# Moving the two top levels' products to the front of each chunk step in a gated linear recurrence

## The chip, the core and the metric

The kernel runs on one core of one Trainium2 chip. The metric is the device time of one execution in microseconds. The core's engines work side by side, each through its own instruction stream in order, and wait for each other on semaphores: TensorE (PE in the profile, with its weight loads as PEld), VectorE (DVE), ScalarE (ACT), GpSimd (POOL) and SyncE (SP), which issues the weight loads from memory.

## What is computed

The reference runs two blocks of two layers each, in float32, on 512 tokens of width 1024. The first block mixes sliding-window attention, forgetting attention and a state-space layer, and then attends to a memory. The second block (512 tokens and 256 context tokens) mixes neighbourhood attention, a gated linear recurrence in two directions and a short convolution, and then runs 16 experts. The change lies in the recurrence of the second block. For each head, with a the running sum of the log gates:

```
def step(s, xs):
    qc, kc, gc, vc = xs
    a = jnp.cumsum(gc, axis=2)
    diff = a[:, :, :, None, :] - a[:, :, None, :, :]
    decay = jnp.exp(jnp.where(causal[:, :, None], diff, -jnp.inf))
    scores = jnp.sum(qc[:, :, :, None, :] * kc[:, :, None, :, :] * decay, axis=-1)
    o = jnp.einsum('bhts,bhsv->bhtv', scores, vc) + jnp.einsum('bhtk,bhkv->bhtv', qc * jnp.exp(a), s)
    a_last = a[:, :, -1:, :]
    s_new = jnp.exp(a_last[:, :, 0, :, None]) * s + jnp.einsum('bhsk,bhsv->bhkv', kc * jnp.exp(a_last - a), vc)
    return s_new, o
```

The scan runs over the context chunks and then over the latent chunks, once forward and once backward, for 6 heads of width 64. The second layer needs no output for the context.

## The kernel before

The kernel is one program per engine, written by hand with semaphores; weights stream from memory through a ring of eight slots. The recurrence uses chunks of 128 tokens, six in all (two of context), and handles two heads at a time, one on each half of the 128 partitions. That makes six passes a layer (`PASSES`: three head pairs, two directions), each of six chunk steps (`FLOW` gives their order, the context chunks first). In layer 0 all six steps of a pass make products; in layer 1 the two context steps update only the state (`wanted`).

The score matrix of a chunk is built by levels. `LEVELS` are block sizes 64, 32, 16, 8, 4, 2, 1; at each level, pairs of neighbouring blocks of tokens meet, with a decay taken from the edge between them, so that the exponentials stay bounded. Levels 0 and 1 are the top levels: their blocks are whole rectangles, so `top_products` (line 705) makes six small matmuls into banks 6 and 7 (one bank for each head), and ScalarE's `top_out` (line 1232) copies the rectangles to a tile that was zeroed once. Levels 2 to 6 and the diagonal (n from 2 to 7) are the masked levels: `products` (line 726) makes twelve 128x128 matmuls into banks 0 to 3 (three levels a bank), and VectorE copies them under a mask (`copy_predicated`, line 1580).

One chunk step of TensorE is, in order: the products, the state's update (`state`, line 772, also in bank 3), and the outputs of the step before (`outputs`, line 743), which take the tiles that ScalarE and VectorE filled. At the first step of a pass the state comes behind the outputs. Behind the last step `turn_keys` (line 692) transposes the next pass's keys into banks 6 and 7, and ScalarE's `keys_out` (line 1226) empties them. At the first step of the fourth and the sixth pass, sums over each head for the norm are made in banks 6 and 7 as well, and ScalarE reads them in `head_deviations` (line 1218).

`claim(b, freer)` (line 1846) makes TensorE wait, before it writes a bank, until the bank's last reader is done. The claim of banks 6 and 7 in `top_products` waits for `top_ready`, which `top_out` of the step before raises, or for ScalarE's copies of the keys or of the sums. The claims of banks 0 to 3 wait for VectorE's masked copies (`product_done`) or its state update (`state_ready`).

Beside a pass, three engines prepare the next one. GpSimd makes the differences of the levels (lines 483, 492 and 493) and scales the queries of levels 0 to 4 (line 499); ScalarE makes the exponentials (lines 1183, 1190, 1196 and 1205); VectorE scales the query tile (line 1550), after two of the four masked copies of the fifth step, and levels 5 and 6 (line 499) in the sixth. ScalarE's program for a pass's first step is: `top_out`, the pair's result (`pair_out`, third and fifth pass) or `head_deviations` (fourth and sixth), the next pass's key exponentials, and its level 0; then `top_out` of the second step, and so on.

Of the kernel before, what the change touches and what calls it, by code (L numbers as in the profile page):

```python
# [51 lines left out]
def build(nc, names, out):  # L52
# [4 lines left out]
    with ctx:  # L57
# [280 lines left out]
        def level_sets(l):  # L338

            early, late = ring_blocks(l)  # L340
            in_ring = lambda at: ring[:, at:at + ALL]
            return [[in_ring(at) for at in early] + [rstd[:, :]],
                    [h_sb[:, n * ALL:(n + 1) * ALL] for n in range(6)] + [in_ring(late[0])]]
# [157 lines left out]
        def top_blocks(d):  # L501

            for n in range(2):
                m = LEVELS[n]
                for at in range(0, P, 2 * m):
                    yield n, m, at + d * m, at + (1 - d) * m
# [133 lines left out]
        def pe_second(pe, me, claim, freed, all_read, mm, weights, project, project_tokens, quarter_squares, add_quarters, attention, unit):  # L640
# [40 lines left out]
            def hgrn(l):  # L681
# [23 lines left out]
                def top_products(i, c):  # L705

                    for n, m, early, late in top_blocks(PASSES[i][1]):
                        v = level_sets(l)[i % 2][n]
                        for hh in range(2):
                            r, base = slice(hh * HD, hh * HD + HD), c * P  # L710
                            if n == 0:
                                claim(6 + hh, "top", hh)
                            ins = mm(banks[6 + hh][early:early + m, late:late + m],
                                     v[r, base + early:base + early + m], v[r, base + late:base + late + m], True, True)
                    ins.then_inc(top_full, 1)

                def level_product(i, c, hh, n):

                    (p, d), r, cs = PASSES[i], slice(hh * HD, hh * HD + HD), slice(c * P, (c + 1) * P)
                    v = level_sets(l)[i % 2]  # L720
                    a = key_tiles[i % 2] if n >= 6 else v[n]
                    bb = hg_q[:, p, :] if n == 7 else v[n]
                    at = (n - 2) % 3 * P
                    return mm(banks[2 * hh + n // 5][:, at:at + P], a[r, cs], bb[r, cs], True, True)

                def products(i, ci):

                    c, last = FLOW[PASSES[i][1]][ci], ci == N_CH - 1
                    for n in range(2, 8):
                        for hh in range(2):  # L730
                            if n == 2:
                                claim(2 * hh, "product")
                            if n == 5:
                                claim(2 * hh + 1, "product" if hh == 0 or last else "state")
                            ins = level_product(i, c, hh, n)
                            if n in (4, 7) and (last or (hh, n) != (1, 7)):
                                ins.then_inc(full_for_dve, 1)
                    if not last:
                        freed["product"] += 1
                    top_products(i, c)  # L740
                    return freed["product"], freed["top"]

                def outputs(i, ci, made):
# [43 lines left out]
                for i in range(len(PASSES)):  # L787
                    for ci in range(N_CH):
                        if ci == 0:
                            pe.wait_ge(scaled_ready, 6 * l + i + 1)  # L790
                            if i:
                                pe.wait_ge(scaled_by_pool, 5 * l + i)
                        made = products(i, ci) if wanted(l, FLOW[PASSES[i][1]][ci]) else None
                        if 0 < ci < N_CH - 1:
                            state(i, ci)
                        if before:
                            outputs(*before)
                        if ci == 0:
                            state(i, ci)
                            if i in (3, 5):  # L800
                                head_sums()
                        if ci == N_CH - 1 and i + 1 < len(PASSES):
                            keys_by_token[0] = turn_keys(i + 1)
                        before = (i, ci, made) if made else None
# [2114 lines left out]
```

## Time and profile before

| | us |
|---|---|
| three runs: lowest, median, highest | 3472.97, 3478.27, 3478.36 |
| the profiled execution | 3478.32 |
| its span, first to last instruction | 3476.5 |
| TensorE busy, share of the span | 3303.7 (95%) |
| VectorE, ScalarE, GpSimd busy | 1103.0, 972.0, 280.6 |
| mean granted TensorE clock, share of 2.4 GHz | 0.979 |

Times in the profile are counted from the first instruction of the span. Nearly every matmul stands under one helper's line (L1862), so a group is told by its tiles: in the recurrence the masked and the top products read `ring` (even passes, with `rstd` and `const`) or `h_sb` (odd passes), the state reads `work` and `y_sb`, and the outputs read the values (`work`) with the filled tiles (`work`, in odd passes `h_sb` and `ring`). A float32 matmul shows as two records, so the twelve masked products are 24 records and the six top products 12 (form 64x64).

### The profile page before, as it was taken

What the parts mean: (1) busy time and instruction counts of PE and PEld (TensorE: products, weight loads), DVE (VectorE), ACT (ScalarE), POOL (GpSimd) and SP (SyncE); (2) the same over time, 40 slices, a digit from 0 to 9 for tenths busy, and PEclk for the clock granted to TensorE, in tenths of its full rate; (3) what the DMA queues carried; (4) which work ended last, traced back from release to release, by engine and by line L of the source; (5) the groups of instructions that cost most, each with busy time, mean ns of one, the idle gap of its engine ahead of it and who ended that gap; (6) DMA issues with size and microseconds to landing.
All of it is one profiled execution on the core that took longest, in us unless ns stands there. A gap on an engine that the chain in (4) does not pass through costs nothing.

```text
span 3476.5 us, 45670 instructions
## 1 busy us (share of the span) xinstructions
PE 3303.7 (95%) x18910; PEld 1908.0 (55%) x18910; DVE 1103.0 (32%) x2453; ACT 972.0 (28%) x2068; POOL 280.6 (8%) x304
## 2 busy tenths in 40 slices
PE   8999999999999999999999999979999999997999
PEld 4464454875464454775755777533324756763333
DVE  2224451132224461133352456130002344453011
ACT  1344140111335140113232444021113234442110
POOL 0000000110000000110000055010100000340000
PEclk9999999999999999999999999989999999998999
DMA  4221372312221282322101000159993101014997
GB/s 155 97 73 55 103 267 73 122 45 71 73 79 49 73 298 73 122 70 87 41 21 43 19 2 33 61 210 369 356 340 126 44 31 43 1 62 145 391 409 306
DMA packets 120269, 437.67 MB, mean 126 GB/s; under 512 B 13168, under 2 KB 15344, under 8 KB 119424
## 3 DMA queue, kind: packets, MB, share of 16 engines
q1 hardware_dynamic: 113040, 407.45, 32.3%
q0 software_dynamic: 7024, 27.30, 2.3%
q8 instruction: 152, 2.49, 0.3%
q14 instruction: 53, 0.43, 0.0%
HBM read 422.08 MB, written 12.62 MB: 125 GB/s over the span
## 4 chain that ended last, share of the span: by engine, by line
PE 87%; DVE 5%; DMA 4%; ACT 3%; issue 1%; SPq 0%; POOL 0%; DVEq 0%; ACTq 0%; POOLq 0%
PE bank L1862 84%; DMA ring<-in_stream 2%; PE bank L2000 1%; DMA work<-tokens,slot_tok 1%; DMA h_sb<-in_stream 1%; PE bank L910 0%; ACT work L2263 0%; DVE work L2442 0%; DVE work L2444 0%; DVE work L1627 0%; DMA work<-in_stream 0%; PE bank L2103 0%; DVE small L1626 0%; DVE work L2471 0%; ACT y_sb L2223 0%
## 5 line engine op out<-in xcount | busy, mean ns | idle before, releaser
L1862 PE MATMUL bank<-h_sb,ring 128*128 128x512 f32 (+2 forms) x3104 | 1185.7, 539 | 22.5 <-ACT h_sb L1135 10.8
L1862 PEld LDWEIGHTS bank<-h_sb,ring 128*128 128x128 f32 (+1 forms) x3104 | 571.0, 189 | 534.1 <-issue 489.1
L1862 PE MATMUL bank<-y_sb,ring 128*128 128x512 f32 (+1 forms) x1056 | 411.0, 548 | 3.3 <-DVEq L229 3.3
L2223 ACT ACTIVATE work<-bank 128x512 f32<-128x512 f32 (+1 forms) x250 | 124.7, 509 | 709.0 <-PE bank L1862 616.1
L1862 PEld LDWEIGHTS bank<-y_sb,ring 128*128 128x128 f32 x1056 | 199.7, 190 | 207.2 <-issue 197.8
L1862 PE MATMUL bank<-ring,h_sb 128*128 128x128 f32 (+2 forms) x2144 | 284.7, 311 | 1.4 <-ACT work L1298 0.7
L1862 PE MATMUL bank<-work 128*64 128x128 f32 (+7 forms) x1808 | 254.5, 347 | 16.4 <-ACT work L2263 4.7
L1862 PEld LDWEIGHTS bank<-ring,h_sb 128*128 128x128 f32 (+2 forms) x2144 | 232.2, 185 | 43.1 <-issue 39.9
L1862 PE MATMUL bank<-ring,work 128*64 128x512 f32 (+2 forms) x920 | 225.1, 561 | 2.8 <-DMA ring<-in_stream 2.6
L1862 PEld LDWEIGHTS bank<-work 128*64 128x64 f32 (+2 forms) x1808 | 158.6, 163 | 90.2 <-issue 57.9
L1862 PE MATMUL bank<-y_sb,work 128*64 128x128 f32 (+2 forms) x920 | 170.9, 437 | 1.1 <-DMA work<-in_stream 0.6
L2263 ACT ACTIVATE work<-work,small 128x256 f32<-128x256 f32 (+4 forms) x188 | 108.9, 579 | 194.2 <-DVEq L229 194.0
L2223 ACT ACTIVATE y_sb<-bank 128x512 f32<-128x512 f32 (+1 forms) x163 | 87.0, 557 | 202.5 <-PE bank L1862 175.1
L1862 PEld LDWEIGHTS bank<-ring,work 128*64 128x64 f32 (+1 forms) x920 | 63.6, 130 | 104.1 <-issue 104.1
L2234 ACT ACTIVATE h_sb<-x_sb 128x1024 f32<-128x1024 f32 (+1 forms) x56 | 47.6, 895 | 247.2 <-DVEq L229 241.1
L1862 PE MATMUL bank<-work,const 64*128 64x128 f32 (+4 forms) x440 | 101.7, 420 | 6.8 <-DVE h_sb L2616 3.7
L2000 PEld LDWEIGHTS bank<-const,work 128*128 128x128 f32 x576 | 69.0, 141 | 58.3 <-issue 40.0
L1862 PEld LDWEIGHTS bank<-y_sb,work 128*64 128x64 f32 (+1 forms) x920 | 61.7, 133 | 70.6 <-issue 65.8
L1862 PE MATMUL bank<-work,y_sb 128*64 128x64 f32 (+1 forms) x400 | 95.8, 390 | 4.4 <-issue 2.9
L2000 PE MATMUL bank<-const,work 128*128 128x128 f32 x576 | 84.5, 275 | 11.4 <-ACT y_sb L2223 10.7
L1862 PE MATMUL bank<-h_sb,work 128*64 128x128 f32 (+3 forms) x544 | 90.1, 372 | 5.0 <-issue 3.7
L2471 DVE TENSOR_SCALAR work<-work,small 128x256 f32<-128x256 f32 (+4 forms) x220 | 82.8, 419 | 4.0 <-DVE small L2468 0.2
(322 smaller groups left out, 3464.1 us busy)
## 6 DMA issues: line engine op xcount, KB each, us to landing
ring<-in_stream SPq DMA_DIRECT2D x578, 512.0 KB, 4.7
y_sb<-in_stream SPq DMA_DIRECT2D x110, 512.0 KB, 8.2
h_sb<-in_stream SPq DMA_DIRECT2D x40, 512.0 KB, 14.9
work<-in_stream SPq DMA_DIRECT2D x20, 512.0 KB, 15.5
work<-in_bias SPq DMA_DIRECT2D x2, 2688.0 KB, 10.2
tokens<-work POOLq DMA_DIRECT2D x10, 512.0 KB, 5.1
work<-forget POOLq DMA_DIRECT2D x2, 1536.0 KB, 7.0
x_sb<-in_xT SPq DMA_DIRECT2D x4, 512.0 KB, 6.2
```

The source lines that it names most:

```text
L1862: return nc.tensor.matmul(o, a, b, start=first, stop=last, skip_group_check=True)
L2000: ins = nc.tensor.transpose(banks[b][:, j * P:(j + 1) * P], scores_in(i - 1, s)[:, kb * P:(kb + 1) * P], ident)
L2223: me.link(A(o, i, func, **kw), freed_by_act, wait=False)
L2234: me.link(A(dst[:, k:k + 2, :], src[:, k:k + 2, :], ACT.Square), squares_ready, wait=False)
L2263: me.link(A(at, banks[s][:, 0:u["nk"]] if raw else at, ACT.Exp, bias=nmax[:, j:j + 1], scale=1.0 if raw else -1.0, accum_out=rsum[:, j:j + ...
L2471: me.link(V.tensor_scalar(p, p, r[:, s:s + 1], None, ALU.mult), prob_ready, wait=False)
```

## The change

In each chunk step that makes products, the top products are issued ahead of the masked levels' products instead of behind them. Nothing else is edited.

```
 def products(i, ci):

     c, last = FLOW[PASSES[i][1]][ci], ci == N_CH - 1
+    top_products(i, c)
     for n in range(2, 8):
         for hh in range(2):
             if n == 2:
...
                 ins.then_inc(full_for_dve, 1)
     if not last:
         freed["product"] += 1
-    top_products(i, c)
     return freed["product"], freed["top"]
```

## Rows read from the trace of the kernel before

**Rows 1.** Windows: stretch; busy us of PE, PEld, DVE, ACT, POOL; PEclk, DMA.
```profile
2017.00:2171.00 154.00, 144.45 (x2155) 117.79 (x2153) 101.81 (x194) 80.95 (x216) 95.95 (x97) 0.96 0.05 19
2998.00:3109.00 111.00, 104.68 (x1499) 84.13 (x1500) 70.94 (x146) 58.80 (x172) 67.46 (x95) 0.94 0.07 26
```

**Rows 2.** Timeline of TensorE, one chunk step of layer 0: start us, us, operation.
```profile
2029.53 1.16 PE L1862 MATMUL bank<-ring 64*128 64x128 f32 x16
2030.52 0.39 PE L1862 MATMUL bank<-rstd,const 64*128 64x128 f32 x4
2030.74 0.39 PE L1862 MATMUL bank<-work,const 64*128 64x128 f32 x4
2031.06 0.53 PE L1862 MATMUL bank<-ring 64*64 64x64 f32 x12
2031.52 0.34 PE L1862 MATMUL bank<-work,y_sb 128*64 128x64 f32 x4
```

**Rows 3.** Timeline of TensorE, five waits; in brackets idle us and releaser.
```profile
2040.44 1.00 PE L1862 MATMUL bank<-ring 64*128 64x128 f32 x3 [2.68 <-DVE work L1580]
...
2067.59 1.00 PE L1862 MATMUL bank<-h_sb 64*128 64x128 f32 x3 [1.29 <-DVE h_sb L1580]
...
2097.10 1.16 PE L1862 MATMUL bank<-h_sb 64*128 64x128 f32 x16 [1.88 <-DVE ring L499]
...
2111.03 1.00 PE L1862 MATMUL bank<-h_sb 64*128 64x128 f32 x3 [1.15 <-DVE h_sb L1580]
...
3013.22 1.00 PE L1862 MATMUL bank<-ring 64*128 64x128 f32 x3 [1.22 <-DVE work L1580]
```

**Rows 4.** Windows after these waits; the third number from the right is PEclk.
```profile
2041.00:2048.00 7.00, 6.93 (x58) 5.54 (x60) 2.90 (x7) 1.46 (x5) 2.00 (x3) 0.54 0.01 2
2068.00:2073.00 5.00, 4.86 (x49) 3.72 (x48) 3.04 (x7) 0.70 (x3) 0.15 (x1) 0.66 0.01 3
2098.00:2103.00 5.00, 5.00 (x70) 3.72 (x68) 2.21 (x5) 1.91 (x6) 2.23 (x3) 1.00 0.00 0
2112.00:2117.00 5.00, 5.00 (x60) 4.05 (x58) 1.90 (x5) 2.38 (x6) 5.00 (x7) 0.66 0.02 3
3014.00:3021.00 7.00, 7.00 (x60) 5.27 (x62) 2.45 (x6) 2.29 (x9) 2.23 (x4) 0.53 0.01 2
```

**Rows 5.** Timelines of ScalarE and TensorE, layer 0, third pass.
```profile
2076.68 0.87 ACT L1214 ACTIVATE acc_o<-bank 128x512 f32<-128x512 f32 x2 [0.76 <-PE bank L1862]
...
2080.82 0.59 ACT L1242 ACTIVATE work<-bank 64x128 f32<-64x128 f32 x3
...
2081.54 0.53 PE L1862 MATMUL bank<-ring 64*64 64x64 f32 x12
```

**Rows 6.** The same, layer 0's fourth pass, layer 1's third and fourth.
```profile
2106.02 0.75 ACT L1242 ACTIVATE ring<-bank 64x128 f32<-64x128 f32 x3
...
2106.83 0.53 PE L1862 MATMUL bank<-h_sb 64*64 64x64 f32 x12
...
3044.20 0.53 PE L1862 MATMUL bank<-ring 64*64 64x64 f32 x12 [0.28 <-ACT work L1242]
...
3062.05 0.75 ACT L1242 ACTIVATE ring<-bank 64x128 f32<-64x128 f32 x3
...
3063.22 0.53 PE L1862 MATMUL bank<-h_sb 64*64 64x64 f32 x12
```

**Rows 7.** The same, layer 0, start of the fifth pass.
```profile
2124.13 0.87 ACT L2223 ACTIVATE y_sb<-bank 128x512 f32<-128x512 f32 x2 [1.20 <-PE bank L698]
...
2124.24 1.16 PE L1862 MATMUL bank<-ring 64*128 64x128 f32 x16
```

**Rows 8.** Timelines of VectorE and GpSimd, layer 0, passes one to three.
```profile
2035.17 4.73 DVE L1550 TENSOR_TENSOR ring<-ring,work 128x768 f32<-128x768 f32 x1
...
2053.23 1.01 POOL L499 TENSOR_TENSOR ring<-ring,work 128x384 f32<-128x384 f32 x1 [2.32 <-ACT ring L1205]
...
2089.30 1.02 DVE L1550 TENSOR_TENSOR ring<-ring,work 128x768 f32<-128x768 f32 x1
```

More of the change, by code:

```diff
@@ L728, in products @@
                     c, last = FLOW[PASSES[i][1]][ci], ci == N_CH - 1
+                    top_products(i, c)
                     for n in range(2, 8):
@@ L739, in products @@
                         freed["product"] += 1
-                    top_products(i, c)
                     return freed["product"], freed["top"]
```

## The prediction

> **What bounds the kernel now.** I read the page first (TensorE busy nearly all of the span), then the chain of waits (TensorE throughout), so a change matters only by the TensorE time that it adds or frees. The change touches the recurrence alone, so the next view is the busy time by engine in its two stretches: 144.45 us of 154 in layer 0 and 104.68 of 111 in layer 1, with VectorE, ScalarE and GpSimd each under two thirds busy [rows 1]. The reader is to see that TensorE is the bound and that only some 16 us in both stretches are not matmuls.
>
> Next, the timeline of TensorE in one undisturbed chunk step [rows 2]: twelve masked products from 2029.53 to 2031.06 (1.53 us), then the top products to 2031.52 (0.46 us), then the state. The top products write banks 6 and 7, and they wait for ScalarE's copy of the tops of the step before; the masked products write banks 0 to 3 and wait for VectorE. Today ScalarE therefore has the 1.53 us of masked products as grace beyond the start of the step.
>
> Last, the waits of TensorE: the five longest for VectorE are 2.68, 1.29, 1.88, 1.15 and 1.22 us [rows 3]. What they cost is more than their length: in the stretches after them the granted clock is 0.54, 0.66, 1.00, 0.66 and 0.53 of 2.4 GHz, a mixture of its two levels 2.4 and 1.2 GHz [rows 4]. Lost there: 7 us x 0.46 = 3.2, 5 x 0.34 = 1.7, nothing, 1.7 and 7 x 0.47 = 3.3 us. Before each fall the engine had stood idle for over a microsecond; a wait of 1.88 us was once not followed by one.
>
> **The change, part by part.** No instruction is added or removed, no DMA moves, and SP's queue is not passed. In 60 chunk steps (36 in layer 0; 24 in layer 1, where the two context chunks make no products) the six top matmuls go ahead of the twelve masked ones. Three things shift: the wait for ScalarE moves 1.53 us forward, the full signals of banks 0 to 3 come 0.46 us later in the step, and ScalarE gets its tops 1.53 us earlier.
>
> The order itself: four masked records take 0.22 us (2030.52 to 2030.74), the four before the tops 0.32 [rows 2], so a change of group costs about 0.1 us. The step keeps as many changes of group as it had, so I take 0; by that row it lies between -0.1 and +0.1 a step, 6 us either way over 60.
>
> (A) ScalarE late. Queued on TensorE behind the moved wait are now the masked products, the state and the outputs, so whatever ScalarE is late against the start of the step is lost, at most 1.53 us more than today: loss = 1.53 minus the slack that the tops have today. In most steps the slack exceeds 1.53 and the loss is nothing (cover: ScalarE's copy of 0.6 to 0.75 us is long done). It is short where ScalarE has the long chain of a pass's first step ahead of that copy. Layer 0, third pass: from 2076.68 ScalarE works without a break through five groups (pair result, square, key exponentials, level exponential, tops) and ends at 2080.82 + 0.59 = 2081.41; the tops start at 2081.54 [rows 5]. A semaphore from ScalarE takes 0.06 us (2106.77 to 2106.83 [rows 6]), so the slack is 0.07 and the loss 1.46. The chain starts from TensorE's outputs of the pass before, which the change doesn't make earlier, so ScalarE won't run ahead. The fifth pass repeats it: 1.46. Fourth pass: the copy ends at 2106.77, the tops start at 2106.83, loss 1.53. Layer 1, third pass: the tops already wait 0.28 us for ScalarE, loss 1.53; the fifth pass is alike with no slack: 1.53. Layer 1, fourth pass: copy done 3062.80, tops at 3063.22, slack 0.36, loss 1.17 [rows 6]. Sum 8.7 us.
>
> (B) Pass starts, layer 0. Turning the keys uses banks 6 and 7 too. In the fifth pass's start ScalarE empties them from 2124.13 to 2125.00 while the next pass's masked products start at 2124.24 [rows 7]; today these cover it. With the tops first, TensorE waits 0.76 + 0.06, less the first top product that runs in between, so 0.7 us. In four passes (the fourth pass's start falls into the 1.88 us wait): 2.8 us. Layer 1 starts its passes with two states, which cover it; without them it would cost the same 0.7 each.
>
> (C) The head sums of passes four and six use these banks as well. No row isolates that wait; it is the same kind of copy as in rows 7, so between 0 and 0.7 each; I take 0.5 in the sixth pass of both layers, 1.0 (in pass four it lies inside A).
>
> (D) What is freed. The masked products' lateness of 0.46 costs nothing at the waits of rows 3 as such: VectorE starts its copies 0.46 later, and TensorE, with the tops behind it, comes to the wait 0.46 later. A gain comes where VectorE's end is set by something else. The 2.68 us wait is one: VectorE's query scaling took 4.73 us beside an unbroken run of GpSimd work, against 1.02 undisturbed [rows 8]; its end is GpSimd's, so 0.46 is gained there, and the same in layer 1's first pass (0.46). The 1.29 us wait is the other kind: GpSimd stood idle 2.32 us waiting for ScalarE's level exponential [rows 8], which follows the copy of the tops in ScalarE's program; with earlier tops GpSimd ends earlier, and the wait goes (-1.3). The 1.88 us wait shrinks to the key wait, because (A) delays TensorE but not GpSimd: about -1.2. Sum -3.4 us. What is late next is ScalarE's copy, as in (A).
>
> By the Trainium skill ("SBUF — State Buffer", SBUF: two separate sides) VectorE and GpSimd hold their shared port for a whole instruction, whichever starts first. VectorE's 4.73 us outlasts any one GpSimd instruction near it, so the trace shows it passed over several times; by the rule it would wait for one only, the two gains of 0.46 would go, and the sum would be 0.9 us higher.
>
> Waits: 8.7 + 2.8 + 1.0 - 3.4 = +9.1 us.
>
> (E) The clock. (A) makes five new waits of 1.2 us and more outside the slow stretches (layer 0 passes three and five, layer 1 passes three to five). Of five such waits today four are followed by a fall. Bounds: nothing to 5 x 3.3 = 16.5 us. The waits nearest in length (1.29 and 1.15) lost 1.7 us each, so I take four falls at 1.7: +6.8. Gone are the 1.7 after the 1.29 us wait and, as an even chance, the 3.3 after layer 1's first wait, which shrinks from 1.22 to 0.8: -3.4. Net +3.4.
>
> Total +12.5 us. The profiled execution took 3478.32 us (span 3476.5 plus 1.8 around it), 0.05 from the median of the runs shown, so no correction: 3478.3 + 12.5 = 3491 us.
>
> **Rivals.** (1) The forecast: ScalarE's copy becomes what TensorE waits for, 3491.
> (2) The clock doesn't fall at the new waits (the 1.88 us wait speaks for it, the four others against): 9.1 - 3.4 = +5.7, about 3484, or less if the new order of groups gains a little: no change that can be measured.
> (3) Faster: ScalarE's earlier tops pull the whole chain ScalarE, GpSimd, VectorE forward in every pass, not only in the second, and all five waits vanish with their slow stretches: 8.2 + 9.9 = -18 us, 3460; with half of them 3469. It decides if in passes three to five ScalarE's chain hangs on the tops. Rows 5 speak against it: that chain starts on the outputs and runs without a break.
>
> **How the numbers follow.** The measurement can tell about 0.2% (7 us) from no change. Forecast 0.70, rival 2 0.22, rival 3 0.08. The range: below, rival 2 with some of the order's -6 us, 3480; above, 9.1 + 16.5 less the 1.7 that is gone for sure, 3502, and a microsecond for the order: 3503. That leaves out some 2 in 10, the faster case and the ends. Slower 0.70, same 0.22, faster 0.08.
>
> **What would show it.** In the profile of the changed kernel: (A) TensorE idle at the start of the third chunk step of layer 0's third to fifth passes, and of the fourth step in layer 1's, with ScalarE's tops copy as releaser, 1 to 2.5 us each; (B) 0.4 to 0.8 us for ScalarE's key copy after each turn of keys in layer 0; (D) no wait of TensorE in the second pass's last step; (E) a clock under 0.7 in the 5 us after several of (A). The two stretches together should last some 12 us longer. I am wrong if ScalarE isn't the releaser, if the 1.99 us of tops and masked products in an undisturbed step become over 2.1 or under 1.9, or if the recurrence gets shorter.

## The result, and the profile after

The changed kernel took 3492.17 us (median of seven runs, 3486.78 to 3496.47) against 3478.33 us for the kernel before beside it (seven runs, 3472.97 to 3484.68). The ratio is 1.0034, with a 95% interval of 1.0022 to 1.0046: slower by 0.34%. The forecast was 3491, between 3480 and 3503.

From the page of the kernel after, the span and the totals by engine:

```profile
span 3492.7 us, 45670 instructions
PE 3307.9 (95%) x18910; PEld 1910.6 (55%) x18910; DVE 1096.9 (31%) x2453; ACT 971.5 (28%) x2068; POOL 278.1 (8%) x304
```

TensorE's busy time is 3307.9 us against 3303.7, so most of the 16 us between the two spans is not work. Where they arose is read from the timeline: a recurrence lasts from its first transposition of keys (L698) to the first output projection behind it. The windows of after, from mark to mark and up to a tenth of a microsecond wider (columns as in [rows 1]):

```profile
2017.70:2175.10 157.40, 144.50 (x2158) 117.85 (x2156) 97.64 (x194) 81.11 (x216) 94.47 (x97) 0.97 0.05 19
3002.00:3122.70 120.70, 106.55 (x1506) 86.28 (x1504) 69.26 (x146) 61.58 (x176) 69.82 (x97) 0.92 0.07 24
```

and of before, between the same marks:

```profile
2016.65:2171.00 154.35, 144.80 (x2157) 118.13 (x2155) 101.81 (x194) 81.09 (x216) 96.03 (x97) 0.96 0.05 19
2994.46:3108.71 114.25, 105.21 (x1505) 84.42 (x1503) 71.60 (x146) 61.94 (x176) 70.72 (x97) 0.94 0.07 25
```

Between the marks themselves layer 0 grew from 154.35 to 157.30 us and layer 1 from 114.25 to 120.62, together 9.3. The other 7 us of this pair of executions lie before, between and behind the two stretches, where no instruction moved; the experiments come back to them.

The undisturbed chunk step answers to [rows 2]. Tops and first masked products now stand in one record, because the same tile feeds both: 28 records, 12 of them the tops. Timeline of TensorE, after:

```profile
2031.85 1.62 PE L1862 MATMUL bank<-ring 64*64 64x64 f32 x28
2033.30 0.39 PE L1862 MATMUL bank<-rstd,const 64*128 64x128 f32 x4
2033.52 0.39 PE L1862 MATMUL bank<-work,const 64*128 64x128 f32 x4
2033.84 0.34 PE L1862 MATMUL bank<-work,y_sb 128*64 128x64 f32 x4
```

From 2031.85 to 2033.84 is 1.99 us, as before: in a step without waits the new order costs nothing. The waits tell another story. TensorE's waits of after, in the same view as [rows 3]:

```profile
2021.20 2.35 PE L1862 MATMUL bank<-ring 64*64 64x64 f32 x28 [2.65 <-ACT y_sb L2223]
2041.55 1.00 PE L1862 MATMUL bank<-ring 64*128 64x128 f32 x3 [1.00 <-DVE work L1580]
...
2078.79 1.62 PE L1862 MATMUL bank<-ring 64*64 64x64 f32 x28 [1.58 <-ACT work L1242]
2096.96 1.80 PE L1862 MATMUL bank<-h_sb 64*64 64x64 f32 x28 [0.56 <-ACT y_sb L2223]
2102.45 1.89 PE L1862 MATMUL bank<-h_sb 64*64 64x64 f32 x28 [0.26 <-ACT ring L1222]
2106.86 1.62 PE L1862 MATMUL bank<-h_sb 64*64 64x64 f32 x28 [0.94 <-ACT ring L1242]
2112.97 1.00 PE L1862 MATMUL bank<-h_sb 64*128 64x128 f32 x3 [1.06 <-DVE h_sb L1580]
2124.58 1.79 PE L1862 MATMUL bank<-ring 64*64 64x64 f32 x28 [0.56 <-ACT y_sb L2223]
2133.04 1.62 PE L1862 MATMUL bank<-ring 64*64 64x64 f32 x28 [1.58 <-ACT work L1242]
...
3049.09 2.45 PE L1862 MATMUL bank<-ring 64*64 64x64 f32 x28 [2.13 <-ACT work L1242]
3070.23 2.75 PE L1862 MATMUL bank<-h_sb 64*64 64x64 f32 x28 [2.42 <-ACT ring L1242]
3090.22 2.54 PE L1862 MATMUL bank<-ring 64*64 64x64 f32 x28 [2.13 <-ACT work L1242]
```

Of the five long waits for VectorE in [rows 3] two are left in this list, 1.00 us instead of 2.68 and 1.06 instead of 1.15; in their place stand waits for ScalarE: for its copy of the tops (L1242), of the keys (L2223) and of the head sums (L1222). The key wait of 0.56 us stands at the start of each of layer 0's passes from the second to the sixth.

The clock in the stretches after the five new long waits (2079, 2133, 3049, 3070, 3090), windows of after as in [rows 4]:

```profile
2079.00:2084.00 5.00, 5.00 (x62) 4.07 (x58) 2.23 (x5) 3.50 (x7) 5.00 (x7) 0.66 0.00 0
2133.00:2138.00 5.00, 4.96 (x86) 4.21 (x88) 2.17 (x5) 4.33 (x10) 5.00 (x6) 1.00 0.01 3
3049.00:3054.00 5.00, 4.91 (x58) 4.24 (x60) 2.29 (x5) 3.02 (x9) 5.00 (x8) 0.66 0.01 3
3070.00:3075.00 5.00, 4.77 (x56) 4.20 (x58) 3.31 (x8) 3.29 (x9) 5.00 (x8) 0.66 0.01 3
3090.00:3095.00 5.00, 4.78 (x56) 4.16 (x58) 2.29 (x5) 3.15 (x9) 5.00 (x9) 0.66 0.01 3
```

Four of five fell, each by 0.34 over 5 us, or 1.7 us. They went different ways after the same wait: 1.58 us in layer 0's third and fifth pass, and a fall only after the one in the third.

Rows of ScalarE and TensorE that answer to [rows 5] and [rows 6] (third pass of layer 0, fourth of layer 1) and to [rows 7] (start of layer 0's fifth pass):

```profile
2078.14 0.59 ACT L1242 ACTIVATE work<-bank 64x128 f32<-64x128 f32 x3
...
3069.43 0.75 ACT L1242 ACTIVATE ring<-bank 64x128 f32<-64x128 f32 x3
...
2123.84 0.87 ACT L2223 ACTIVATE y_sb<-bank 128x512 f32<-128x512 f32 x2 [2.73 <-PE bank L698]
```

ScalarE's copy ends at 2078.73 and TensorE starts at 2078.79; 3070.18 and 3070.23; 2124.71 and, with the first top product running ahead, 2124.58. Each time it is ScalarE that releases TensorE.

### The profile page after: what moved, and what is told of

Read it like the earlier page. It is cut to its first block, busy times and chain, and to the rows that moved or that the text cites. A ratio compares the mean times of both kernels' runs of the same rounds, so it can differ in the third digit from the quotient of the medians.

```text
span 3492.7 us, 45670 instructions
## 1 busy us (share of the span) xinstructions
PE 3307.9 (95%) x18910; PEld 1910.6 (55%) x18910; DVE 1096.9 (31%) x2453; ACT 971.5 (28%) x2068; POOL 278.1 (8%) x304
## 4 chain that ended last, share of the span: by engine, by line
PE 87%; DVE 5%; ACT 4%; DMA 3%; issue 1%; SPq 0%; POOL 0%; DVEq 0%; ACTq 0%; POOLq 0%
PE bank L1862 84%; DMA ring<-in_stream 2%; PE bank L2000 1%; ACT work L2263 1%; DMA h_sb<-in_stream 1%; PE bank L910 0%; ACT h_sb L2368 0%; ACT y_sb L2223 0%; DVE work L2442 0%; DVE work L2444 0%; ACT cpad L1183 0%; DMA work<-in_stream 0%; DVE work L1627 0%; PE bank L2103 0%; DMA work<-tokens,slot_tok 0%
## 5 line engine op out<-in xcount | busy, mean ns | idle before, releaser
L1862 PE MATMUL bank<-h_sb,ring 128*128 128x512 f32 (+2 forms) x3104 | 1187.0, 538 | 22.5 <-ACT h_sb L1135 10.8
L2223 ACT ACTIVATE work<-bank 128x512 f32<-128x512 f32 (+1 forms) x250 | 124.7, 509 | 711.9 <-PE bank L1862 619.4
L2223 ACT ACTIVATE y_sb<-bank 128x512 f32<-128x512 f32 (+1 forms) x163 | 87.0, 557 | 218.9 <-PE bank L1862 173.8
## 6 DMA issues: line engine op xcount, KB each, us to landing
work<-in_stream SPq DMA_DIRECT2D x20, 512.0 KB, 15.4
```

The lines of the kernel that those rows point to most:

```text
L1862: return nc.tensor.matmul(o, a, b, start=first, stop=last, skip_group_check=True)
L2223: me.link(A(o, i, func, **kw), freed_by_act, wait=False)
```

## Experiments

The theory: ScalarE is late at seven steps, because a pass's first step gives it a long chain ahead of the second step's copy of the tops; the moved wait exposes that, and the clock makes it worse. Rivals: the loss lies at the pass starts, or in the new order as such. All kernels below compute everything. In their traces the helper's line is L1866 (L1865 in the third), the copy of the tops L1246 (L1242).

**One: only the late steps.** The tops go first in seven steps alone: layer 0's passes three to five, third step, and layer 1's passes two to five, fourth step. (Layer 1's second pass, with a wait of 0.32 us in after, isn't among the six steps of the prediction's (A).) The edit is given against after, as in all experiments.

```
-top_products(i, c)
+first = ci == 2 + l and i in ((2, 3, 4), (1, 2, 3, 4))[l]
+if first:
+    top_products(i, c)
 for n in range(2, 8):
...
+if not first:
+    top_products(i, c)
```

> The top products go first only in seven of the 60 chunk steps, those in which the profile after shows TensorE waiting for ScalarE's copy of the tops (third step of layer 0's passes three to five, fourth step of layer 1's passes two to five); in the other 53 they stay behind the masked ones. Theory (ScalarE late, and the clock after it): these steps alone cost 8.7 us of waits and four falls of the clock at 1.7 us, less the 1.9 us wait at layer 0's fourth pass start that they cover: 8 to 15 us slower than before, some 3490. Rival (the cost is spread: the new order of groups in every step, or the pass starts): within 3 us of before.

Measured: 3491.5 us against 3479.22 for before beside it, ratio 1.0033 (1.0021 to 1.0045). Seven of 60 steps give a loss of the size of the whole one. TensorE's waits at six of them:

```profile
2082.61 1.62 PE L1866 MATMUL bank<-ring 64*64 64x64 f32 x28 [1.39 <-ACT work L1246]
2107.63 1.62 PE L1866 MATMUL bank<-h_sb 64*64 64x64 f32 x28 [1.53 <-ACT ring L1246]
...
3024.86 1.62 PE L1866 MATMUL bank<-h_sb 64*64 64x64 f32 x28 [0.67 <-ACT ring L1246]
...
3044.54 2.75 PE L1866 MATMUL bank<-ring 64*64 64x64 f32 x28 [2.13 <-ACT work L1246]
3066.16 2.75 PE L1866 MATMUL bank<-h_sb 64*64 64x64 f32 x28 [2.91 <-ACT ring L1246]
3086.73 1.62 PE L1866 MATMUL bank<-ring 64*64 64x64 f32 x28 [2.13 <-ACT work L1246]
```

The 1.53 us of layer 0's fourth pass is to the hundredth the loss that step (A) wrote down for it. It moved the time little, though: that pass lasted 28.90 us, against 29.09 before, with the wait for VectorE behind it grown from 1.15 to 1.52 us and the 1.88 us wait at its start gone. This profile shows only half of the timed loss: its recurrences are 6.2 us longer than before's two on average (table below). One part that hides in it is the first pass, where nothing was moved: it lasted 27.18 us instead of 28.72 and 28.97, without the 2.68 us wait.

**Two: everything but the late steps.** The same edit with the condition turned round.

```
+first = not (ci == 2 + l and i in ((2, 3, 4), (1, 2, 3, 4))[l])
```

> The complement: the top products go first in 53 steps and stay behind the masked ones in the seven steps with the late copy. Theory: left are the pass starts (+2.8 us) and the head sums (+1.0), against what ScalarE's and GpSimd's earlier work frees in the first two passes of either layer (-2.2 us of waits, -3.4 us of slow clock): -4 to +2 us, about 3476. Rival (spread cost): 8 us or more slower than before.

Measured: 3480.21 us, ratio 1.0007 (0.9994 to 1.0019), no change that can be measured. The new order as such, which 53 of 60 steps keep here, is out as a cause of the loss, and the two parts add up within their intervals (0.33% and 0.07%, for 0.34% together). Its waits show that gains and losses both lie in this part: key waits of 0.56 us stand at the starts of layer 0's second, third and sixth pass as in after, the fifth waits 0.99 us for VectorE instead, and the 1.88 us wait of [rows 3] is halved:

```profile
2096.56 1.62 PE L1866 MATMUL bank<-h_sb 64*64 64x64 f32 x28 [0.98 <-DVE ring L499]
```

**Three: ScalarE copies the second step's tops ahead of the keys.** The change stays, and in passes three to five ScalarE's program puts that copy in front of the next pass's key exponentials.

```
+ahead = (1, 2)[l] if 2 <= i < 5 else None
 for ci in range(N_CH):
-    if wanted(l, FLOW[PASSES[i][1]][ci]):
+    if wanted(l, FLOW[PASSES[i][1]][ci]) and ci != ahead:
...
+    if ci == 0 and ahead is not None:
+        top_out(i, ahead)
```

> All 60 steps have the top products first, as in the changed kernel, but in passes three to five ScalarE copies the tops of the pass's second step (layer 1: of its first step with products) ahead of the next pass's key exponentials instead of behind them and a level's. Theory: the copy is then done by the start of the next step, the waits of 1 to 2.4 us in these steps go, with their slow stretches, and the time comes to 3474 to 3480. Rival (the wait for ScalarE isn't what costs): it stays within 3 us of the changed kernel, about 3490.

Measured: 3484.18 us, ratio 1.0010 (1.0000 to 1.0021): some two thirds of the loss came back, less than the expected 3474 to 3480. The three long waits for ScalarE in layer 0 are gone, and layer 1's 2.13, 2.42 and 2.13 us became 1.26, none and 0.91. What is late next shows at the start of layer 0's fourth pass. TensorE:

```profile
2095.45 1.62 PE L1865 MATMUL bank<-h_sb 64*64 64x64 f32 x28 [2.46 <-DVE ring L499]
```

TensorE finds VectorE still scaling level 6 there (levels 5 and 6 are its last work for a coming pass); the third pass ahead of it lasted 22.82 us instead of 26.63 and 24.91 in after's two profiles. So a copy that comes in time shows that ScalarE's chain is the cause of most of the loss, and that the pass has a second chain, GpSimd and VectorE preparing the next pass, not far behind.

**Four: the pass starts as before.** The change everywhere but in the first step of layer 0's passes.

```
+first = l or ci > 0
```

> As the changed kernel, but in the first step of each of layer 0's passes the top products stay behind the masked ones, so that these cover ScalarE's copy of the turned keys. Theory: the five waits of 0.56 us and what follows each (0.73 us in all) go, 3 to 4 us faster than the changed kernel, and without the 2.65 us wait at the first pass another 1 to 2 us of clock: 3486 to 3489. Rival (these waits are taken back by later ones): no change against the changed kernel.

Measured: 3489.28 us, ratio 1.0022 (1.0010 to 1.0033). The key waits of 0.56 us are gone from the trace. Layer 0's recurrence lasted 154.29 us, against 157.30 in after and 154.95 in its second profile; less the time that the half clock took, 149.2 against 152.2 and 151.5. The time is 3 us under after's, of the size of step (B), but the intervals of the two ratios overlap: that the key waits cost something is shown by the trace, how much only roughly by the times.

**Five and six: the two kernels once more.** Before and after unchanged, one profile each, to see what of the 7 us outside the recurrences and of the clock is chance.

> The kernel before, unchanged, for a second profile. In the first pair of profiles 9.3 us of the 16.2 us between the spans lie inside the two recurrences and 6.9 us outside them, where no instruction differs. If the part outside is chance, this execution's stretches outside (ahead, between, behind) differ from the first one's by several us as well, and its recurrences last 268 us within 5 us. Rival (the change reaches into the work behind it, over the weights' arrival): the stretches outside stay within 1 us of the first profile.

> The changed kernel once more, for a second profile beside that of the kernel before. Chance: recurrences of 278 us within 3 us, and stretches outside that lie within the spread of the other profiles. Rival (a reach into the work behind): the stretch between the recurrences is again 3 us or more longer than in the profiles of the kernel before.

Measured: 3482.83 us for before, 3487.26 for after, one execution each. For all profiled executions, the lengths between the marks above, what the half clock took of them (over windows of 2 us, length times one minus PEclk, summed), and the rest of the span:

| | layer 0 | layer 1 | both | of it half clock | both less that | rest of the span |
|---|---|---|---|---|---|---|
| before | 154.35 | 114.25 | 268.6 | 13.6 | 255.0 | 3207.9 |
| before again | 151.09 | 117.02 | 268.1 | 15.4 | 252.7 | 3212.9 |
| after | 157.30 | 120.62 | 277.9 | 15.4 | 262.5 | 3214.8 |
| after again | 154.95 | 120.59 | 275.5 | 12.0 | 263.5 | 3210.0 |
| one | 151.17 | 123.45 | 274.6 | 17.0 | 257.6 | 3215.4 |
| two | 150.76 | 115.82 | 266.6 | 10.3 | 256.3 | 3207.3 |
| three | 153.92 | 116.17 | 270.1 | 11.9 | 258.2 | 3211.5 |
| four | 154.29 | 120.67 | 275.0 | 15.4 | 259.6 | 3212.2 |
| seven | 147.51 | 111.68 | 259.2 | 5.1 | 254.1 | 3212.3 |

The rest of the span differs by 5 us between two executions of the same program, in either direction, and the repeated pair turns the sign round (3210.0 under 3212.9). The stretch between the recurrences, 827.0 us in the first profile of after, is 821.8 in the second, against 823.5 and 822.8 in before. So the 7 us outside the recurrences in the first pair are no effect that these profiles show; by the granted clocks in the traces they are the half clock, which took 58 us of the rest in before, 61 in before again, 65 in after and 57 in after again. Less that, the rest is 3149.9 and 3151.5 us for before and 3149.9 and 3153.2 for after. Inside, after is longer in every pairing, by 6.9 to 9.8 us. The two columns behind "both" part this only roughly: half clock ahead of a wait for another engine shortens that wait, so not all of it is added to the time (in after a fall at 2022 lies ahead of the wait at 2041.55).

**Seven: the tops first only where other work covers the wait.** What the first four runs leave: first in all steps except the seven late ones, layer 0's six pass starts, and the four steps behind the head sums, so in 43 of 60. (The second line of the edit is broken here for its length.)

```
+first = (not (ci == 2 + l and i in ((2, 3, 4), (1, 2, 3, 4))[l])
+         and not (l == 0 and ci == 0) and not (i in (3, 5) and ci == 1 + l))
```

> The top products go first only in steps where the traces show ScalarE's copy done by the start of the step: not in the seven late ones, not in the first steps of layer 0's passes (keys), not behind the head sums in passes four and six. Theory: what was freed stays, and the key and head sum waits go: 3 us faster than the kernel with all but the late steps, so 0 to 6 us faster than before, 3472 to 3479. Rival (VectorE's own waits take the place of each that is removed): no faster than before, within 2 us of the kernel with all but the late steps.

Measured: 3472.32 us (eleven runs, 3468.89 to 3477.01) against 3477.99 for before beside it (fifteen runs), ratio 0.9982 (0.9973 to 0.9991). It beats both kernels. Less the half clock its two stretches are as long as before's, 254.1 us against 252.7 and 255.0; the gain is in the clock, 5.1 us lost instead of 13.6 and 15.4. The timed executions agree: each has its mean granted clock on record, 0.9808 on average for these eleven and 0.9789 for the fifteen of before, which over the span is 6.9 us less half clock (standard error 1.7). Timeline of TensorE, then windows:

```profile
2045.51 1.00 PE L1866 MATMUL bank<-ring 64*128 64x128 f32 x3 [2.65 <-DVE work L1584]
2096.14 1.16 PE L1866 MATMUL bank<-h_sb 64*128 64x128 f32 x16 [0.98 <-DVE ring L499]
...
2110.06 0.99 PE L1866 MATMUL bank<-h_sb 64*128 64x128 f32 x3 [0.43 <-DVE h_sb L1584]
...
3011.36 1.00 PE L1866 MATMUL bank<-ring 64*128 64x128 f32 x3 [0.75 <-DVE work L1584]
```

```profile
2110.00:2115.00 5.00, 4.80 (x72) 3.98 (x72) 3.09 (x9) 3.25 (x10) 5.00 (x7) 1.00 0.02 3
3012.00:3019.00 7.00, 6.60 (x98) 5.49 (x100) 3.33 (x9) 4.07 (x11) 4.29 (x8) 1.00 0.00 0
```

The waits of 1.15 and 1.22 us in [rows 3] became 0.43 and 0.75, and in the stretches after them the clock is 1.00 instead of 0.66 and 0.53. The 2.68 us wait of the first pass stays (2.65), and a fall behind it.

## Why the prediction was right, step by step

**The whole.** Forecast inside the two recurrences: +12.5 us, of it +9.1 from waits and +3.4 from the clock. By the mean of two executions of each kernel: +8.4 (276.7 less 268.4), of it +9.2 from waits (263.0 less 253.9) and -0.8 from the clock (13.7 less 14.5). By layer the waits were forecast at 4.8 and 4.3 and came to 5.1 and 4.1. The timed ratio times 3478 gives +11.8 us, 7.7 to 16.0, which holds both sums. So the mechanism was right, and the waits have the forecast's size in sum, though the single pairs give 7.6 to 10.8. In part that sum is luck: (A) to (C) came to 10.8 instead of 12.5 (7.6, 2.5 and 0.7 below), and what (D) frees, by what is left, to 1.6 instead of 3.4. The clock's term isn't settled by four profiles; (E) comes back to it.

**(A)** was right in cause and place: experiment one has a loss of the whole size, three takes most of it back. Its sum, 8.7 us, measured 7.6. In layer 0 the waits are the losses: 1.58, 0.94 and 1.58, forecast at 1.46, 1.53 and 1.46; the fourth pass lost less, as the key and head-sum waits ahead of it had delayed TensorE already (without them, in experiment one, it waited 1.53). In layer 1 the waits, 2.13, 2.42 and 2.13, look larger than the 1.53 that the step gave as the most, but a wait is not a loss. There the masked products of the same step used to wait for VectorE. Timeline of TensorE, before, layer 1's fourth pass:

```profile
3059.87 0.94 PE L1862 MATMUL bank<-h_sb 64*128 64x128 f32 x12
3061.73 1.00 PE L1862 MATMUL bank<-h_sb 64*128 64x128 f32 x3 [0.93 <-DVE h_sb L1580]
...
3063.67 0.34 PE L1862 MATMUL bank<-work,y_sb 128*64 128x64 f32 x4
```

From the step's first product to the state is 3.80 us instead of the undisturbed 1.99, the rest of it waiting, of which this row shows 0.93; in after it is the wait and the undisturbed 1.99, 4.41, so the step lost 0.61 (forecast 1.17, the head sums' wait again having come first). In the third pass the same stretch was 2.66 us (3042.00 to 3044.66) and is 4.12: 1.46 lost, and the fifth is alike (forecast 1.53 each). The stretch from the step's first product to its state, not the idle time ahead of one instruction, is what a change of order has to be read by.

**(B)** was 0.7 a start and measured 0.56 as idle time; from the key turn to the pass's first product it is 1.43 us (2123.15 to 2124.58) instead of 0.81 [rows 7], 0.62 more, 2.5 in four starts. The prediction doesn't say which four; the five starts behind a turn of keys without the fourth pass's fit. The first pass's start has no price in it, and there the step waited 2.65 us instead of 1.02 and 0.81; the 2.68 us wait later in the pass, which shrank, swallowed that.

**(C)** was put at 0.5 in the sixth passes; they waited 0.26 in layer 0 and 0.42 in layer 1.

**(D)** was half right. The 2.68 us wait shrank, by 1.7 instead of 0.46, yet for the reason given, that GpSimd sets the end of VectorE's query scaling. It ends 23.2 to 23.3 us after the pass's key turn in both profiles of both kernels; only TensorE comes later. Timeline of VectorE of after, to be held against [rows 8]:

```profile
2037.96 3.04 DVE L1550 TENSOR_TENSOR ring<-ring,work 128x768 f32<-128x768 f32 x1
...
2142.79 1.80 DVE L1550 TENSOR_TENSOR ring<-ring,work 128x768 f32<-128x768 f32 x1
```

The Trainium skill's rule ("SBUF — State Buffer", SBUF: two separate sides), by which VectorE would wait for one GpSimd instruction only, fits no better here than before: 3.04 us are more than an undisturbed 1.02 and the longest GpSimd instruction beside it (1.80) together. In the second pass the chain seemed to go as foretold: GpSimd waits 0.33 us for ScalarE where it waited 2.32, and TensorE's wait is gone.

```profile
2051.66 1.00 POOL L499 TENSOR_TENSOR ring<-ring,work 128x384 f32<-128x384 f32 x1 [0.33 <-ACT ring L1205]
```

But the repeated before has no such wait of TensorE either, though GpSimd waited 2.06 us in it, and neither has experiment one, which leaves this pass as it was. So (D) had the wrong cause here: what made the 1.29 us wait of the first profile was VectorE's query scaling, which took 3.34 us in it and 1.53 in the repeat (1.51 and 1.52 in after). VectorE in the second pass of before, and of before again:

```profile
2063.70 3.34 DVE L1550 TENSOR_TENSOR y_sb<-y_sb,work 128x768 f32<-128x768 f32 x1
...
2068.47 1.53 DVE L1550 TENSOR_TENSOR y_sb<-y_sb,work 128x768 f32<-128x768 f32 x1
```

The 1.3 us and the clock's 1.7 behind it were there in one execution of three, and a gain priced from that one profile was mostly not there to be had. What (D) missed is the row at 2142.79 above. The masked products' lateness of 0.46 us "costs nothing" was a step that failed: in the fifth pass the scaling of the queries now meets GpSimd's last multiply and takes 1.80 us instead of 1.01, VectorE's masked copies come later, and the pass's last step, from its first product to the next turn of keys, takes 4.04 us instead of 3.39 (2142.01 to 2145.40 in before). TensorE, after:

```profile
2143.99 2.16 PE L1862 MATMUL bank<-ring 64*64 64x64 f32 x27
...
2148.03 0.87 PE L698 MATMUL bank<-const,cpad 128*128 128x128 f32 x6
```

The third pass has the same, with a scaling of 2.03 us instead of 1.02 [rows 8] and a last step of 4.28 instead of 3.38. In the repeated after they met in the third pass (1.81) and not in the fifth (0.93, with a last step of 3.39). The loss is 0.65 to 0.90 us in a pass in which they meet.

**(E)** was right on what falls behind (A). Four of the five new waits were followed by a fall of 1.7 us, as taken, in after and in after again, though not the same four: in the repeat the third pass kept its clock and the fifth lost it. Windows of after again, behind its waits of 1.59 us each:

```profile
2076.50:2081.50 5.00, 5.00 (x90) 4.32 (x90) 2.31 (x6) 4.13 (x11) 5.00 (x7) 1.00 0.00 0
2129.00:2134.00 5.00, 5.00 (x64) 4.12 (x60) 2.29 (x5) 3.46 (x7) 5.00 (x7) 0.66 0.01 3
```

It left one out: the first pass's start, where the clock was 0.66 over the 5 us from 2021 in after and from 2020 in after again, behind waits of 2.65 and 2.66 us, and 1.00 there in both profiles of before. The falls that go or shrink were forecast at 3.4 us. With 8.5 of new falls and a balance of -0.8 over two executions of each kernel they come to 9.4 here (6.8 to 12 by single pairs). But two executions of each are few. By the mean granted clocks on record, 0.9783 for the seven timed executions of after and 0.9787 for the 35 of before beside experiments one to four, half clock took 76 and 74 us of the span: 1.7 us more for after, with a standard error of 1.5. That excludes neither the forecast's +3.4 nor the profiles' -0.8, so whether this term was mis-sized stays open. A fall that the forecast kept, and that is gone in both profiles of after, is the one behind the 1.15 us wait in layer 0's fourth pass: a wait of 1.06 us is still there in after, but the stretch behind it ran at 1.00 instead of 0.66:

```profile
2112.00:2117.00 5.00, 3.89 (x54) 3.06 (x56) 3.71 (x9) 1.95 (x5) 5.00 (x6) 1.00 0.00 0
```

Why it kept its clock there is open; a wait's length alone does not tell it.

**The rivals.** Rival two, that the clock would not fall at the new waits, is refuted by their rows, and its sum, +5.7 us, lies under the timed 7.7 to 16.0. Inside the recurrences of the four profiles it is no further from +8.4 than the forecast's +12.5, since falls went elsewhere there. Rival three lost as it was written, since in passes three to five ScalarE's chain hangs on the outputs and not on the tops: in after's third pass ScalarE stood idle for 2.30 us, with its first tops copied, until TensorE's outputs let the chain start at 2074.01. But part of its gain can be had: experiment seven, freed of the late steps, has shorter waits and fewer falls, and the "half of it" that the rival priced at 9 us: 268.4 less 259.2, timed at 6 (3 to 9).

## What to carry to other kernels

Before a group of matmuls is moved to the front of a step, list for each step of the loop how long before that point the engine that empties its bank is done; the move costs in the few steps where that engine has extra work, here 7 of 60. Where the bank is also used for something else, here in ten more steps, the move costs a little; with these left out as well it paid 6 us, without that nothing that could be measured (experiments seven and two). So make the order a condition on the step. Price clock falls as a balance, count those that the change can end as carefully as those that it starts, and profile the kernel before twice, since a single wait or fall may be there in one execution only. Read a fall's worth from many executions where their mean clock is on record.

## What the runs showed of the hardware

The same program's recurrence, with the same result in time within 0.5 us (268.6 and 268.1), was made up differently in two executions: 27.00 and 23.51 us for layer 0's second pass, 19.01 and 22.01 for layer 1's fourth. In layer 1's fourth pass one execution had a half-clock stretch, which took 3.4 us, and the other none; in layer 0's second pass the clock took 3.2 and 1.3 us, and one execution had a wait of 1.29 us more. Equal waits were followed by a fall or not (1.58 us, then 0.66 or 1.00 of full clock), and a longer wait did not always fall where a shorter did (2.13 us at 3086.73 in experiment one, followed by 1.00).

```profile
3087.00:3092.00 5.00, 5.00 (x85) 4.31 (x84) 2.75 (x7) 2.99 (x8) 5.00 (x9) 1.00 0.01 3
```

One VectorE multiply of 128x768 took between 0.93 and 4.74 us over these runs: 0.93 with no GpSimd instruction beside it, 4.73 beside four in a row. Which of the two gives way can change without any edit. In the second pass of before and of before again the multiply began 0.25 and 0.29 us behind the same GpSimd instruction; once it took 3.34 us and GpSimd's next instruction 1.81, once 1.53 and GpSimd's next 2.56.
